# Stick-breaking attention with queries on partitions: sigmoid and a running product by scan in place of softplus and triangular matmuls

## The chip, the cores and the metric

The kernel runs as one program on all 8 NeuronCores of one Trainium2 chip (two dies of four cores). Each core computes 512 of the 4096 tokens of the output. The metric is the device time of the slowest core in microseconds (us). A profile shows one execution; its "span" runs from the first to the last instruction of a core.

## What is computed

One layer, `x + y @ w_out`, in float32, where `y` joins three token mixers fed by `rmsnorm(x) @ w_in`: sliding-window attention (6 heads of 64), an mLSTM (4 heads of 96) and stick-breaking attention (4 heads of 64). The change is in the third:

```
z = einsum('bhqd,bhkd->bhqk', q_blk, kf) * scale
before = key_pos[None, :] < q_pos[:, None]
u = jnp.where(before, jax.nn.log_sigmoid(-z), 0.0)
rem = lax.cumsum(u, axis=3, reverse=True) - u
a = jnp.where(before, jnp.exp(jax.nn.log_sigmoid(z) + rem), 0.0)
return jnp.einsum('bhqk,bhkd->bhqd', a, vf)
```

The weight of a key is therefore sigmoid(z) of that key times the product of (1 - sigmoid(z)) over all later keys that the query may see.

## The kernel before

A core owns four query tiles of 128 tokens: tile j of its own is tile 8j+7 of its view of the sequence. Five stages follow one another, each a block of instruction streams with hand-written semaphores; a stage starts when all engines have left the one before.

1. `project_view` (L149): keys and values of all 4096 tokens for every mixer, in 16 groups of 256 tokens. TensorE multiplies each operand as a high and a low part (three matmuls for one product). The stick-breaking keys `ks` are kept as a high part by ScalarE (L297) and a low part by VectorE (L424), and both go to DRAM (L223). TensorE's PSUM ring waits on `ks_split` (L336).
2. `project_own` (L436): the core's own queries and gates. The stick-breaking queries are split the same way (L558, L635) and rearranged by eight DMAs (`load_queries`, L860).
3. `window_and_states` (L1194): rotary embedding and the mLSTM chunk states. It loads the mLSTM keys and values in segments (L1185); behind the last segment SyncE issues constants and the first four groups of stick-breaking keys and values (L1241 to L1243).
4. `stick` (L909): keys on partitions. A unit is one key tile of 128 keys against up to 512 query columns: 88 units, 8 of four heads x 128 queries, 16 of two heads x 256, 32 of one head x 384 and 32 of one head x 512, from the newest key tile to the oldest. Per unit: TensorE z (L1043, L1044), ScalarE exp and ln (L985, L991), VectorE clamp, cast to a high part and its share of the low part (L1129, L1138, L1141), GpSimd the rest of the low part (L1114), TensorE a triangular matmul for the running sum within the tile, the totals for the carry and the carry itself (L1079, L1086, L1100), ScalarE exp (L999), TensorE weights x values (L1055). ScalarE and VectorE copy the carry (L1010, L1150). Rings of four buffers let TensorE run z two units ahead. The last instruction multiplies the result with a gate (L1158).
5. `local` (L1348): window attention, mLSTM output and the projection by `w_out`. It is untouched but for where its constants and the high parts of `w_out` lie.

Of the kernel before, what the change touches and what calls it, by code (L numbers as in the profile page):

```python
# [148 lines left out]
def project_view(nc, A, gate_raw, h_own, stored, space, first_in):  # L149
# [3 lines left out]
    with ExitStack() as ctx:  # L153
# [39 lines left out]
        with nc.Block() as block:  # L193
            @block.sync
            def _(sp):
# [130 lines left out]
            def _(pe):  # L326
                norm.total(pe, 0)

                def wait_bank(u):
# [106 lines left out]
def project_own(nc, A, own, gate_raw, cols, decay, segments, inputs, stored, first_in):  # L436
# [23 lines left out]
    with ExitStack() as ctx:  # L460
# [1347 lines left out]
```

## Time and profile before

| what | us |
|---|---|
| median of 3 runs | 1113.49 (1112.57 to 1113.6) |
| span of the profiled execution, slowest core (core 3) | 1105.7 |
| spans of the eight cores | 1087.9 to 1105.7 |
| VectorE's first instruction of `stick` | 715.18 |
| VectorE's last instruction of `stick` starts | 979.42 |

The profile gives the span of its execution and not that execution's own device time. The median of the runs lies 7.8 us above the span; those 7.8 us are taken as what lies around the span, before and after the change. In the rows further down, busy time of an engine, mean time of one instruction and the idle time ahead of it with the one that ended it (`<-`) are given. PE is TensorE's matmul, PEld its weight load, DVE VectorE, ACT ScalarE, POOL GpSimd, SPq the DMA issues of SyncE. An fp32 matmul shows as two MATMUL records and two LDWEIGHTS.

### The profile page before, as it was taken

Reading aid. Unit: us, or ns where it says so; the run is one execution under the profiler, and the core shown is the slowest. Engines: PE = TensorE matmul, PEld = TensorE weight load, DVE = VectorE, ACT = ScalarE, POOL = GpSimd, SP = SyncE. Lnnn points to the kernel's source line nnn. Section 1 sums busy time; section 2 is a strip of 40 time slices with the busy share of each in tenths; the row PEclk is TensorE's granted clock in tenths of the full one; section 3 lists DMA queues with packets and bytes.
Section 4 is the critical chain, followed back from the end, with each engine's and each line's share of the span. In section 5 each row is a group of like instructions: output and inputs, shape, how many; then the busy total and the mean of one; then the engine's idle time right before and its main releaser. Section 6 shows DMA issues by size and latency. Waiting matters only on the chain. (4 is left out here: it accounts for less than half of the span.)

```text
span 1105.7 us, 15200 instructions; the slowest of 8 cores (1087.9 to 1105.7 us)
## 1 busy us (share of the span) xinstructions
PE 1005.2 (91%) x6136; PEld 846.1 (77%) x6136; DVE 594.9 (54%) x959; ACT 453.2 (41%) x782; POOL 104.1 (9%) x128
## 2 busy tenths in 40 slices
PE   1779999999999999998999994799999999976977
PEld 1779999999999999998888894687655444435755
DVE  5556556666666655542563204657765666554521
ACT  3423433434333333332435211157766666662220
POOL 0000000000000000000000002123222222211000
PEclk9899999999999999999889996999999999996989
DMA  3522322232222332232224717936321150005110
GB/s 109 181 77 97 124 80 82 96 101 102 84 97 78 124 104 97 96 106 96 87 91 139 190 59 256 227 85 180 97 76 29 29 102 1 1 13 90 45 49 39
DMA packets 60453, 105.38 MB, mean 95 GB/s; under 512 B 9632, under 2 KB 45344, under 8 KB 57824
## 3 DMA queue, kind: packets, MB, share of 16 engines
q1 hardware_dynamic: 60384, 104.42, 31.2%
q8 instruction: 49, 0.80, 0.3%
q14 instruction: 20, 0.16, 0.1%
HBM read 69.73 MB, written 29.16 MB: 89 GB/s over the span
## 5 line engine op out<-in xcount | busy, mean ns | idle before, releaser
L347 PE MATMUL a_chan_ps<-a_h_hi,a_wc_hi 128*128 128x256 f32 x640 | 186.3, 291 | 11.1 <-DVE a_h_lo L141 8.5
L348 PE MATMUL a_chan_ps<-a_h_lo,a_wc_hi 128*128 128x256 f32 x640 | 182.0, 284 | 0.0
L349 PE MATMUL a_chan_ps<-a_h_hi,a_wc_lo 128*128 128x256 f32 x640 | 181.8, 284 | 0.0
L361 PE MATMUL a_tok_ps<-a_wt_hi,a_h_hi 128*128 128x264 f32 (+1 forms) x512 | 160.1, 313 | 7.4 <-DVE a_wt_lo L383 7.3
L362 PE MATMUL a_tok_ps<-a_wt_lo,a_h_hi 128*128 128x264 f32 (+1 forms) x512 | 159.2, 311 | 0.0
L363 PE MATMUL a_tok_ps<-a_wt_hi,a_h_lo 128*128 128x264 f32 (+1 forms) x512 | 159.1, 311 | 0.0
L347 PEld LDWEIGHTS a_chan_ps<-a_h_hi,a_wc_hi 128*128 128x128 f32 x640 | 123.7, 193 | 12.5 <-DVE a_h_lo L141 9.2
L348 PEld LDWEIGHTS a_chan_ps<-a_h_lo,a_wc_hi 128*128 128x128 f32 x640 | 123.8, 193 | 0.4
L349 PEld LDWEIGHTS a_chan_ps<-a_h_hi,a_wc_lo 128*128 128x128 f32 x640 | 123.6, 193 | 0.0
L361 PEld LDWEIGHTS a_tok_ps<-a_wt_hi,a_h_hi 128*128 128x128 f32 x512 | 97.1, 190 | 8.1 <-DVE a_wt_lo L383 7.8
L1129 DVE SCALAR_TENSOR_TENSOR s_e<-s_e,s_z_ps 128x512 f32<-128x512 f32 (+1 forms) x88 | 56.2, 639 | 79.0 <-ACT s_e L991 78.1
L362 PEld LDWEIGHTS a_tok_ps<-a_wt_lo,a_h_hi 128*128 128x128 f32 x512 | 97.2, 190 | 0.0
L363 PEld LDWEIGHTS a_tok_ps<-a_wt_hi,a_h_lo 128*128 128x128 f32 x512 | 96.9, 189 | 0.0
L1114 POOL TENSOR_TENSOR s_sp_lo<-s_e,s_sp_hi 128x192 fp32r<-128x192 f32 (+1 forms) x88 | 73.1, 831 | 206.3 <-DVE s_sp_hi L1138 206.3
L389 DVE COPY a_km_tok<-a_turn_ps 128x768 f32<-128x768 f32 x16 | 15.3, 957 | 141.8 <-PE a_turn_ps L375 141.8
L985 ACT ACTIVATE s_e<-s_z_ps 128x512 f32<-128x512 f32 (+1 forms) x88 | 49.2, 559 | 71.0 <-PE s_z_ps L1044 66.7
L1055 PE MATMUL s_o_ps<-s_a,i_values 128*64 128x128 f32 (+3 forms) x256 | 76.2, 454 | 0.0
L96 DVE TENSOR_REDUCE a_col_sum<-a_squares 128x256 f32<-128x2048 f32 x16 | 61.0, 3810 | 27.1 <-ACT a_squares L89 27.1
L417 DVE SCALAR_TENSOR_TENSOR a_conv<-a_km_raw,a_cw,a_conv 128x256 f32<-128x256 f32 x144 | 69.8, 485 | 5.2
L614 PE MATMUL b_acc<-b_h_hi,b_w_hi 128*128 128x512 f32 (+1 forms) x152 | 59.5, 392 | 4.8 <-DVE b_w_lo L622 4.8
L614 PE MATMUL b_acc<-b_h_lo,b_w_hi 128*128 128x512 f32 (+1 forms) x152 | 58.8, 387 | 0.0
L614 PE MATMUL b_acc<-b_h_hi,b_w_lo 128*128 128x512 f32 (+1 forms) x152 | 58.7, 387 | 0.0
(254 smaller groups left out, 1816.2 us busy)
## 6 DMA issues: line engine op xcount, KB each, us to landing
a_xt<-in_x_view SPq DMA_DIRECT2D x16, 1024.0 KB, 4.9
tok<-a_tok SPq DMA_DIRECT2D x16, 652.0 KB, 3.0
b_w_raw<-in_w_own SPq DMA_DIRECT2D x20, 512.0 KB, 3.5
i_k_space<-ks SPq DMA_DIRECT2D x32, 256.0 KB, 4.3
km<-a_km_tok SPq DMA_DIRECT2D x16, 384.0 KB, 2.7
r_v<-tok SPq DMA_DIRECT2D x3, 1552.0 KB, 15.7
r_km<-km SPq DMA_DIRECT2D x3, 1536.0 KB, 9.6
ks<-a_ks_hi SPq DMA_DIRECT2D x16, 256.0 KB, 2.6
```

Of the source, the lines that this page charges most:

```text
L96: self.nc.vector.tensor_reduce(self.col_sum[:], self.squares[:].rearrange("p k t -> p t k"), AX.X, ALU.add).then_inc(self.summed, 1)
L347: nc.tensor.matmul(out, wc_hi[:, i, k, :], hi[:, k, :], start=(k == 0), stop=False)
L348: nc.tensor.matmul(out, wc_hi[:, i, k, :], lo[:, k, :], start=False, stop=False)
L349: mm = nc.tensor.matmul(out, wc_lo[:, i, k, :], hi[:, k, :], start=False, stop=(k == KC - 1))
L361: nc.tensor.matmul(out, hi[:, k, t], wt_hi[half][:, k, :], start=(k == 0), stop=False)
L362: nc.tensor.matmul(out, hi[:, k, t], wt_lo[half][:, k, :], start=False, stop=False)
L363: mm = nc.tensor.matmul(out, lo[:, k, t], wt_hi[half][:, k, :], start=False, stop=(k == KC - 1))
L417: nc.vector.scalar_tensor_tensor(out=conv[:, m, :], in0=src[:, m, tap:tap + GROUP], scalar=cw[:, m, tap:tap + 1], in1=conv[:, m, :], op0=A ...
L614: mm = nc.tensor.matmul(out, stationary, moving, start=(k == 0 and n == 0), stop=(k == KC - 1 and n == 2))
L1055: mm = nc.tensor.matmul(o_ps[rows, h // 2, c:], values[group % KRING][:, t, h * HEAD:(h + 1) * HEAD], a[b][:, m * w:(m + 1) * w], start=Fa ...
L1114: nc.gpsimd.tensor_tensor(sp_lo[b][:, first], sp_[b][:, first], sp_hi[b][:, first].bitcast(F32), ALU.subtract).then_inc(lo_done, 1)
L1129: mm = nc.vector.scalar_tensor_tensor(out=sp_[b][:, 0:width], in0=e[b][:, 0:width], scalar=LOG_TO, in1=z_ps[:, b, 0:width], op0=ALU.min, o ...
```

## The change

Stick-breaking is rewritten with queries on partitions and keys along the row. A unit is now one own query tile against a block of 512 keys, for a pair of heads: 1024 columns, 40 units (blocks of keys from the newest to the oldest; the first blocks meet one own tile, the last two meet all four). Per unit:

- TensorE: z as two fp32 matmuls with 64 contraction rows each and 512 columns; later eight transposes of 128 x 128 of the weights and eight fp32 matmuls of 128 columns with 64 output rows.
- ScalarE: sigmoid of 1024 columns out of PSUM, and a copy of the 1024 transposed columns out of PSUM.
- VectorE: 1 - sigmoid (tensor_scalar), two running products of 512 columns by `tensor_tensor_scan`, two copies of two columns (the product carried in, and kept); in 8 units also a mask on the newest 128 keys of each head.
- GpSimd: sigmoid x running product, 1024 columns, all of it.

The split of `ks` and of the queries into high and low parts goes, with its VectorE instructions, half of the DRAM writes of `ks` and the eight DMAs of the queries. Three blocks of 512 keys and values are in flight instead of four groups of 256. The fill matmuls of `local` (L1534) read a tile of zeros.

```diff
@@ project_view
-                    sp.wait_ge(ks_split, (g + 1) * KS_BLOCKS)
-                    for part, src in enumerate((ks_hi, ks_lo)):
-                        sp.dma_start(A["ks"][part].rearrange("(b p) t -> p b t", p=P)[:, :, at], src[g % 2][:].bitcast(F32)).then_inc(ks_out[g % 2], 16)
+                    sp.wait_ge(ks_kept, (g + 1) * KS_BLOCKS)
+                    sp.dma_start(A["ks"].rearrange("(b p) t -> p b t", p=P)[:, :, at], ks[g % 2][:]).then_inc(ks_out[g % 2], 16)
...
@@ project_view, ScalarE
-                            act.wait_ge(ks_out[g % 2], 32 * (g // 2))
-                        nc.scalar.activation(ks_hi[g % 2][:, b, :], chan_ps[:, u % 3, 0:GROUP], ACT.Copy).then_inc(ks_hi_done, 1)
+                            act.wait_ge(ks_out[g % 2], 16 * (g // 2))
+                        nc.scalar.activation(ks[g % 2][:, b, :], chan_ps[:, u % 3, 0:GROUP], ACT.Copy).then_inc(ks_kept, 1)
...
@@ project_view, TensorE
-                            pe.wait_ge(ks_split, g * KS_BLOCKS + i - KM_BLOCKS + 1)
+                            pe.wait_ge(ks_kept, g * KS_BLOCKS + i - KM_BLOCKS + 1)
...
@@ project_view, VectorE
-                    for b in range(KS_BLOCKS):
-                        n = g * KS_BLOCKS + b
-                        dve.wait_ge(ks_hi_done, n + 1)
-                        nc.vector.tensor_tensor(ks_lo[g % 2][:, b, :], chan_ps[:, (g * CHAN_BLOCKS + KM_BLOCKS + b) % 3, 0:GROUP],
-                                                ks_hi[g % 2][:, b, :].bitcast(F32), ALU.subtract).then_inc(ks_split, 1)
...
@@ project_own
-                sp.wait_ge(qs_lo_done, 2)
-                inputs.load_queries(sp)
...
-                    if u in (BANKS, BANKS + 1):
-                        pe.wait_ge(qs_lo_done, u - BANKS + 1)
...
@@ StickInputs
+    def load_block(self, queue, i):
+
+        tile, b = (KEY_BLOCKS - 1 - i) * BTILES, i % KEY_RING
+        src = self.A["ks"].rearrange("(m p) t -> p m t", p=P)[:, :, tile * P:(tile + BTILES) * P]
+        queue.dma_start(self.keys[b], src).then_inc(self.kv_in[b], 16)
+        queue.dma_start(self.values[b], self.A["tok"][:, tile:tile + BTILES, VS_AT:]).then_inc(self.kv_in[b], 16)
+
+    def load_consts(self, queue):
+        for dst, src in ((self.before, "before"), (self.ident, "ident")):
...
@@ stick (lines taken out are left out here)
+    units = [(i, j, m) for i in range(KEY_BLOCKS) for j in range(OWN) if 2 * j + 1 >= KEY_BLOCKS - 1 - i for m in range(PAIRS)]
     UNITS = len(units)
     units_through = lambda i: sum(1 for u in units if u[0] <= i)
+    first_of_block = {units_through(i - 1): i for i in range(KEY_BLOCKS)}
+    newest = lambda n: 2 * units[n][1] + 1 == KEY_BLOCKS - 1 - units[n][0]
+    N = KEY_BLOCK
+    ZR, BR, RR, TR, WR, AR = 2, 3, 2, 2, 2, 2
+    zs, y, qs = own["zs"], own["y"], own["qs"]
     with ExitStack() as ctx:
         sb, ps, sem = allocator(nc, ctx, "s_")
+        keys, values, before, ident, const_in, kv_in = inputs.keys, inputs.values, inputs.before, inputs.ident, inputs.const_in, inputs.kv_in
+        beta = [sb(f"beta{b}", [P, 2, N]) for b in range(BR)]
+        rest = [sb(f"rest{b}", [P, 2, N]) for b in range(RR)]
+        left = [sb(f"left{b}", [P, 2, N + 2]) for b in range(TR)]
+        weight = [sb(f"weight{b}", [P, 2, N]) for b in range(WR)]
+        turned = [sb(f"turned{b}", [P, 2, BTILES, P]) for b in range(AR)]
+        carry, zero = sb("carry", [P, OWN * PAIRS, 2]), sb("zero", [P, N])
+        z_ps, t_ps, o_ps = ps("z_ps", [P, ZR * 2, N]), ps("t_ps", [P, 2, BTILES, P]), ps("o_ps", [P, PAIRS, OWN_TOKENS])
         with nc.Block() as block:
             @block.sync
             def _(sp):
+                k = 0
+                for i in range(KEY_RING, KEY_BLOCKS):
+                    sp.wait_ge(z_done, units_through(i - KEY_RING))
+                    sp.wait_ge(av_done, units_through(i - KEY_RING))
+                    inputs.load_block(sp, i)
+                    while k < min(KC, 2 * (i - KEY_RING + 1)):
+                        sp.dma_start(w_out[:, k, :], A["w_out"][:, k, :]).then_inc(w_out_in, 16)
+                        k += 1
                 heads.load_heads(sp)
                 heads.load_rows(sp, 0)
             @block.scalar
             def _(act):
+                act.preload_act_table_set("sigmoid_and_others")
+                act.wait_ge(zero_set, 1)
+                nc.scalar.activation(inputs.warm[:], zero[:], ACT.Copy).then_inc(warm_set, 1)
+                def take(n):
+                    if n < UNITS:
+                        z = n % ZR * 2
                         act.wait_ge(z_done, n + 1)
+                        if n >= BR:
+                            act.wait_ge(weighed, n - BR + 1)
+                        nc.scalar.activation(beta[n % BR][:], z_ps[:, z:z + 2, :], ACT.Sigmoid).then_inc(beta_done, 1)
+                def keep_turned(n):
+                    act.wait_ge(turn_done, n + 1)
+                    if n >= AR:
+                        act.wait_ge(av_done, n - AR + 1)
+                    nc.scalar.activation(turned[n % AR][:], t_ps[:], ACT.Copy).then_inc(turned_kept, 1)
+                take(0)
+                take(1)
+                for s in range(UNITS):
+                    take(s + 2)
+                    keep_turned(s)
             @block.tensor
             def _(pe):
+                pe.wait_ge(zero_set, 1)
+                for m in range(PAIRS):
+                    nc.tensor.matmul(o_ps[:, m, :], zero[:, 0:P], zero[:], start=True, stop=True)
                 def z(n):
                     if n < UNITS:
+                        i, j, m = units[n]
+                        if n in first_of_block:
+                            pe.wait_ge(kv_in[i % KEY_RING], 32 * (i // KEY_RING + 1))
+                        if n >= ZR:
+                            pe.wait_ge(beta_done, n - ZR + 1)
+                        for h in range(2):
+                            at = slice(h * HEAD, (h + 1) * HEAD)
+                            mm = nc.tensor.matmul(z_ps[:, n % ZR * 2 + h, :], qs[at, m, j * P:(j + 1) * P], keys[i % KEY_RING][at, m, :], start=True, stop=True)
                         mm.then_inc(z_done, 1)
+                def turn(n):
+                    pe.wait_ge(weighed, n + 1)
+                    if n:
+                        pe.wait_ge(turned_kept, n)
+                    else:
+                        pe.wait_ge(const_in, 32)
+                    for h in range(2):
+                        for c in range(BTILES):
+                            mm = nc.tensor.transpose(t_ps[:, h, c, :], weight[n % WR][:, h, c * P:(c + 1) * P], ident[:])
+                    mm.then_inc(turn_done, 1)
                 def output(n):
+                    i, j, m = units[n]
+                    pe.wait_ge(turned_kept, n + 1)
+                    for c in range(BTILES):
+                        for h in range(2):
+                            at = (2 * m + h) * HEAD
+                            mm = nc.tensor.matmul(o_ps[h * HEAD:(h + 1) * HEAD, m, j * P:(j + 1) * P], values[i % KEY_RING][:, c, at:at + HEAD],
+                                                  turned[n % AR][:, h, c, :], start=False, stop=True, skip_group_check=True)
+                    mm.then_inc(av_done, 1)
                 z(0)
                 z(1)
                 for s in range(UNITS):
                     z(s + 2)
+                    turn(s)
+                    if s:
+                        output(s - 1)
                 output(UNITS - 1)
             @block.gpsimd
             def _(pool):
+                nc.gpsimd.memset(zero[:], 0.0).then_inc(zero_set, 1)
                 for n in range(UNITS):
+                    pool.wait_ge(scanned, 2 * (n + 1))
+                    if n >= WR:
+                        pool.wait_ge(turn_done, n - WR + 1)
+                    nc.gpsimd.tensor_tensor(weight[n % WR][:], beta[n % BR][:], left[n % TR][:, :, 1:N + 1], ALU.mult).then_inc(weighed, 1)
             @block.vector
             def _(dve):
+                dve.wait_ge(const_in, 32)
                 masks = [0]
+                def prepare(n):
                     if n < UNITS:
+                        i, j, m = units[n]
+                        dve.wait_ge(beta_done, n + 1)
+                        if newest(n):
+                            at = beta[n % BR][:, :, N - P:]
+                            nc.vector.tensor_tensor(at, at, before[:].unsqueeze(1).to_broadcast([P, 2, P]), ALU.mult).then_inc(masked, 1)
                             masks[0] += 1
                             dve.wait_ge(masked, masks[0])
+                        nc.vector.tensor_scalar(rest[n % RR][:], beta[n % BR][:], -1.0, 1.0, ALU.mult, ALU.add).then_inc(rest_done, 1)
+                        if n >= TR:
+                            dve.wait_ge(weighed, n - TR + 1)
+                        last = left[n % TR][:, :, N:N + 1]
+                        if newest(n):
+                            nc.vector.memset(last, 1.0).then_inc(last_set, 1)
+                        else:
+                            dve.wait_ge(carry_done, carried[n])
+                            nc.vector.tensor_copy(last, carry[:, j * PAIRS + m, :].unsqueeze(2)).then_inc(last_set, 1)
+                carried = {n: units.index((units[n][0] - 1, *units[n][1:])) + 1 for n in range(UNITS) if not newest(n)}
+                prepare(0)
+                for n in range(UNITS):
+                    i, j, m = units[n]
+                    dve.wait_ge(rest_done, n + 1)
+                    dve.wait_ge(last_set, n + 1)
+                    t = left[n % TR]
+                    for h in range(2):
+                        nc.vector.tensor_tensor_scan(t[:, h, 0:N][:, ::-1], rest[n % RR][:, h, ::-1], zero[:], t[:, h, N:N + 1], ALU.mult, ALU.add).then_inc(scanned, 1)
+                    prepare(n + 1)
+                    dve.wait_ge(scanned, 2 * (n + 1))
+                    nc.vector.tensor_copy(carry[:, j * PAIRS + m, :].unsqueeze(2), t[:, :, 0:1]).then_inc(carry_done, 1)
...
@@ window_and_states
-                inputs.load_first(sp)
-                for g in range(2, KEY_RING):
-                    inputs.load_group(sp, g)
+                inputs.load_consts(sp)
+                for i in range(KEY_RING):
+                    inputs.load_block(sp, i)
...
@@ local
-                        nc.tensor.matmul(out_ps[:], rounded[:, 0, :], rounded[:, 0:4, :].rearrange("p a b -> p (a b)"), start=True, stop=True)
+                        nc.tensor.matmul(out_ps[:], warm[:, 0:P], warm[:], start=True, stop=True)
```

## Rows read from the trace of the kernel before

**Rows 1.** Windows of core 3: stretch, length, busy times, granted clock, DMA share, GB/s.
```profile
0.00:520.80 520.80, 481.52 (x3584) 478.27 (x3584) 301.48 (x432) 190.31 (x270) 7.34 (x24) 0.99 0.29 100
520.80:665.60 144.80, 138.86 (x712) 120.81 (x712) 52.20 (x81) 51.62 (x80) 0.00 (x0) 0.94 0.40 119
665.60:715.20 49.60, 31.23 (x266) 29.71 (x266) 28.57 (x34) 6.95 (x13) 12.67 (x8) 0.79 0.87 249
715.20:980.90 265.70, 261.79 (x1082) 143.89 (x1082) 166.32 (x331) 170.01 (x320) 73.11 (x88) 0.99 0.26 65
980.90:1105.70 124.80, 91.81 (x492) 73.39 (x492) 46.33 (x82) 34.33 (x101) 10.97 (x8) 0.85 0.24 52
...
715.00:720.00 5.00, 3.67 (x15) 3.34 (x16) 0.69 (x1) 2.36 (x3) 0.00 (x0) 0.68 1.10 224
```
The busy times stand in the order PE, PEld, DVE, ACT, POOL.

**Rows 2.** Timeline of `stick`: the first matmul of two units of 512 columns.
```profile
914.08 0.51 PE L1043 MATMUL s_z_ps<-i_q_space,i_k_space 128*128 128x512 f32 x1
...
917.30 0.50 PE L1043 MATMUL s_z_ps<-i_q_space,i_k_space 128*128 128x512 f32 x1
```

**Rows 3.** Timeline: VectorE's first instruction of `stick`, and its last.
```profile
715.18 0.69 DVE L1120 TENSOR_TENSOR k_qk<-i_q_space 128x512 f32<-128x512 f32 x1 [0.32 <-PEq L1232]
...
979.42 1.22 DVE L1158 TENSOR_TENSOR k_h_own<-s_o_ps,k_zs 128x1024 f32<-128x1024 f32 x1 [4.15 <-PE s_o_ps L1055]
```

**Rows 4.** Groups by line and shape: count, busy us, mean ns of one, idle before.
```profile
L985 ACT ACTIVATE s_e<-s_z_ps 128x512 f32<-128x512 f32 x56 | 33.4, 597 | 45.4 <-PE s_z_ps L1044 41.0 <-PE s_z_ps L1041 4.1
L1138 DVE CAST s_sp_hi<-s_e 128x512 fp32r<-128x512 f32 x56 | 23.9, 427 | 1.9
L1138 DVE CAST s_sp_hi<-s_e 128x384 fp32r<-128x384 f32 x32 | 11.5, 360 | 1.1
```

**Rows 5.** Scans, mask and memset, by line: ns min/median/max, first and last start.
```profile
L774 DVE TENSOR_TENSOR_SCAN k_h_own<-k_h_own x1: 425/425/425, 552.8 to 552.8; 128x128 f32<-128x128 f32 x1
L789 DVE TENSOR_TENSOR_SCAN k_h_own<-k_h_own,b_late x4: 181/182/207, 560.9 to 561.3; 1x32 f32<-1x32 f32 x4
L1135 DVE TENSOR_TENSOR s_e<-s_e,i_before x11: 291/291/692, 721.9 to 884.4; 128x128 f32<-128x128 f32 x8, 128x256 f32<-128x256 f32 x2, 128x512 f32<-128x512 f32 x1
L251 POOL MEMSET a_tok<- x2: 1184/1184/1184, 0.9 to 2.0; 128x1304 f32 x2
```

**Rows 6.** Timeline, GpSimd and VectorE side by side in `window_and_states`.
```profile
687.93 1.48 POOL L1271 TENSOR_TENSOR r_km<-r_km,k_cols 128x768 f32<-128x768 f32 x1
689.37 2.35 POOL L1276 TENSOR_TENSOR r_rot<-k_qk,r_rope 128x1024 f32<-128x1024 f32 x1
691.68 2.33 POOL L1276 TENSOR_TENSOR r_rot<-k_qk,r_rope 128x1024 f32<-128x1024 f32 x1
692.28 2.54 DVE L1311 TENSOR_TENSOR r_km<-r_km,k_cols 128x768 f32<-128x768 f32 x1 [12.87 <-DMA r_v<-tok]
```

**Rows 7.** Timeline in `local`, and GpSimd's line L1430 where it ran alone.
```profile
1022.99 1.28 DVE L1591 TENSOR_TENSOR l_y_lo<-k_h_own,l_y_hi 128x1024 fp32r<-128x1024 f32 x1
1023.14 2.27 POOL L1430 TENSOR_TENSOR j_wq<-j_wq,j_mq 96x512 f32<-96x512 f32 x1
1024.19 1.25 DVE L1646 TENSOR_TENSOR l_small<-l_small 128x6 f32<-128x6 f32 x1
...
L1430 POOL TENSOR_TENSOR l_wq<-l_wq,j_mq x2: 1257/1258/1260, 1001.7 to 1060.0; 96x512 f32<-96x512 f32 x2
```

**Rows 8.** TensorE's pieces: timeline of `stick`, then the chain of waits in `local`.
```profile
730.05 1.05 PE L1094 MATMUL s_c_ps<-s_e,i_raw 128*128 128x128 f32 x8
731.26 0.66 PE L1055 MATMUL s_o_ps<-s_a,i_values 128*64 128x128 f32 x8
...
1070.38 0.43 PE l_out_ps L1528
...
1075.68 0.34 PE l_pt_ps L1560 x3
...
1080.49 0.24 PE l_out_ps L1528
```

More of the change, by code:

```diff
@@ L876, in load_first @@
-    def load_first(self, queue):
-        for dst, src in ((self.raw, "stick_const"), (self.before, "before"), (self.hidden, "hidden"), (self.ident, "ident")):
+        self.space = sb("space", [P, KEY_RING * BLOCK_FLOATS], F32R)
+        self.keys, self.values = [], []
+        for b in range(KEY_RING):
+            at = b * BLOCK_FLOATS
+            self.keys.append(self.space[:, at:at + PAIRS * KEY_BLOCK].bitcast(F32).rearrange("p (m t) -> p m t", m=PAIRS))
+            self.values.append(self.space[:, at + PAIRS * KEY_BLOCK:at + BLOCK_FLOATS].bitcast(F32).rearrange("p (c w) -> p c w", c=BTILES))
@@ new lines, in allocate @@
+        self.warm = sb("warm", [P, KEY_BLOCK], F32R)
+        self.before, self.ident = (sb(n, [P, P]) for n in ("before", "ident"))
+    def weight_parts(self):
+        return [self.space[:, k * D_MODEL:(k + 1) * D_MODEL] for k in range(WEIGHT_ROOM)]
+    def load_block(self, queue, i):
[3 more added lines that the diff above has]
+        queue.dma_start(self.values[b], self.A["tok"][:, tile:tile + BTILES, VS_AT:]).then_inc(self.kv_in[b], 16)
@@ L929, in stick @@
     UNITS = len(units)
-    narrow = lambda n: n < 0 or len(units[n][1]) == H
     units_through = lambda i: sum(1 for u in units if u[0] <= i)
-    copies = [(n, i, slice(heads.start // 2, (heads.stop + 1) // 2)) for n, (i, heads, _, _) in enumerate(units) if heads.stop % 2 == 0 and i < TILES - 1]
-    copy_after = {n: at for at, (n, _, _) in enumerate(copies)}
-    copy_of = {(i, k): at for at, (_, i, pairs) in enumerate(copies) for k in range(pairs.start, pairs.stop)}
+    first_of_block = {units_through(i - 1): i for i in range(KEY_BLOCKS)}
@@ L1047, in output @@
-                def output(n):
-                    if 0 <= n < UNITS:
-                        i, heads, c, _ = units[n]
-                        b, w, _ = size(n)
-                        group, t = i // KGROUP, KGROUP - 1 - i % KGROUP
-                        pe.wait_ge(weighed, n + 1)
-                        for m, h in enumerate(heads):
-                            rows = slice(h % 2 * HEAD, (h % 2 + 1) * HEAD)
-                            mm = nc.tensor.matmul(o_ps[rows, h // 2, c:], values[group % KRING][:, t, h * HEAD:(h + 1) * HEAD], a[b][:, m * w:(m + 1) * w],
-                                                  start=False, stop=True, skip_group_check=True)
-                        mm.then_inc(av_done, 1)
@@ L1345, in _, with local @@
                 update_state(3)
-def local(nc, A, own, cols, snap, heads, ident, rounded, later, w_out, w_hi, w_lo, w_out_in):
+def local(nc, A, own, cols, snap, heads, ident, warm, later, w_out, w_hi, w_lo, w_out_in):
     H, D, E = ML_HEADS, ML_DIM, ML_DIM + 1
@@ L1712, in build @@
             heads = LocalInputs(nc, late, A, own["qk"][:].rearrange("p h d -> p (h d)")[:, 0:ML_HEADS * P])
+            rest = late.enter_context(nc.sbuf_tensor("k_w_out_rest", [P, KC - WEIGHT_ROOM, D_MODEL], F32R))
             with nc.sbuf_tensor("k_w_out", [P, KC, D_MODEL], F32) as w_out:
                 stick(nc, A, own, inputs, w_out, w_out_in, heads)
-            w_out_hi = inputs.weight_parts()
+            w_out_hi = inputs.weight_parts() + [rest[:, k, :] for k in range(KC - WEIGHT_ROOM)]
             with nc.sbuf_tensor("k_w_out_lo", [P, KC, D_MODEL], F32R) as w_out_lo:
-                local(nc, A, own, cols, snap, heads, inputs.ident, inputs.rounded, inputs.raw[:, 0, :], w_out, w_out_hi, w_out_lo, w_out_in)
+                local(nc, A, own, cols, snap, heads, inputs.ident, inputs.warm, inputs.before[:], w_out, w_out_hi, w_out_lo, w_out_in)
 def ranges(*parts):
@@ L1725 @@
 PAIRED = [h * HEAD for h in (0, 3, 1, 4, 2, 5)]
-def stick_constants():
-    c = np.zeros((P, 6, P), np.float32)
-    c[:, 0, :] = -np.tril(np.ones((P, P)))
-    for h in range(2):
-        c[:, 1 + h, [h, 32 + h]] = 1
-        c[[h, 32 + h], 3 + h, :] = -1
-    return c
 def shared_arrays(norm_g, w_in, w_out, q_norm_g, k_norm_g, sinks, conv_w, conv_b, gate_b, mlstm_norm_g):
```

243 lines of the change are left out of this document (24 added, 219 removed).

## The prediction

> **What bounds the kernel now.** I read the windows by stage first [rows 1]: of 1105.7 us `stick` takes 265.7, and TensorE is busy in 261.8 of them, VectorE and ScalarE in 166 and 170, GpSimd in 73. The timeline then shows one unit of 512 columns from its first matmul to that of the next [rows 2]: 3.22 us, with every engine but TensorE idle for part of it. TensorE, and the loop of waits through it, sets the pace. The two projection stages are TensorE's as well: 481.5 of 520.8 and 138.9 of 144.8 us. `stick` runs from 715.18 to its last multiply at 979.42 [rows 3].
>
> **Outside `stick` I cost the change at nothing.** The low parts of `ks` and of the queries are 34 VectorE instructions, beside a TensorE that is busy almost throughout; VectorE itself is busy for only 301 of 521 and 52 of 145 us [rows 1]. TensorE's own matmuls there stay. If that cover were gone, each would still be no longer than the 0.69 us of 512 columns [rows 3], 34 of them below 24 us in all. SyncE issues 16 fewer DMAs in the first stage and eight fewer in the second, and behind the last segment 8 in place of 16; these start after the segment that the stage's end waits for, and the first block must land only when z starts, some 5 us into `stick`. TensorE's next wait there, on the copies of the `km` blocks, doesn't move. Bounds -1 to +1 us, taken 0. `local`, 124.8 us, keeps its work.
>
> **`stick`, per unit of 1024 columns, 40 units.** *ScalarE:* 512 columns out of PSUM take 597 ns [rows 4], so sigmoid and copy of 1024 are at most 1.2 us each, 2.4 in all.
> *GpSimd:* 1024 columns with two inputs took 2.35 and 2.33 [rows 6]. At the rate of the 768 columns in 1.48 it would be 1.97. I take 2.33, from the same size.
> *VectorE:* the cast, 427 and 360 ns for 512 and 384 columns [rows 4], runs at 0.52 ns a column on 0.16 fixed; 1 - sigmoid from SBUF to SBUF should run like it: 0.69 us. The scan is seen once with 128 partitions, 128 columns in 425 ns [rows 5]; with 0.16 fixed that is 2.06 ns a column, 1.22 us for 512. The scans of 32 columns bound it above: (425 - 182)/96 = 2.5 ns a column, 1.45 us. I take 1.22, as the other row has one partition. Two copies of two columns: 0.16 fixed and a wait, 0.19. An instruction that waits for nothing starts 0.08 before the end of the one ahead (1024.19 against 1024.27 [rows 7]). VectorE alone: 2.36 + 0.61 + 0.38 = 3.35 us.
> *TensorE:* an fp32 matmul shows as two records. Eight records of 128 columns are 1.05 us; eight of L1055, whose heads alternate between output halves, 0.66 [rows 8], so the halves overlap. Sixteen such: about 1.0. Eight transposes at 0.34 for three: 0.9. z is four records of 512 columns at (1.05 - 0.27)/7 x 4 = 0.45: 1.8, or 1.3 if the second head, on other rows, starts under the first. Together 3.2 to 3.7; I take 3.4.
>
> **What decides: VectorE and GpSimd take turns.** VectorE's two-input instruction of 768 columns starts at 692.28 under GpSimd's, which ends at 694.01, and ends at 694.82, 0.81 us later, just its columns [rows 6]. GpSimd's 512 columns, 1.26 us alone, took 2.27 because VectorE's L1591 ran to 1024.27; and VectorE's six columns then took 1.25 and ended with GpSimd at 1025.4 [rows 7]. In the change each large VectorE instruction has two SBUF inputs (scan, mask) or is of the cast's fast kind. No row shows a scan against GpSimd. Bounds: it excludes GpSimd throughout, or it doesn't at all and a unit costs 3.4. The nearest rows are two-input VectorE instructions, so I take turns throughout.
> The Trainium skill, "SBUF — State Buffer", section "Who interferes with whom", makes this an exclusive lock, held for the whole instruction, between GpSimd's reads and a VectorE instruction with two SBUF inputs or in a two-port mode. By it the unit is the serial sum; by a port that is shared, it would be 3.4 us.
>
> **The sum.** Unit: GpSimd from the end of 1 - sigmoid 2.2; the copy that it held up 0.05; the other copy 0.19; scans 0.03 + 1.14 + 1.22; 1 - sigmoid 0.61: 5.45 us. ScalarE (2.4) and TensorE (3.4) lie under it: z runs two units ahead, and the weights of unit n want only the transposes of n-2. I add 0.1 for TensorE at its lower clock at times: 5.55.
> Start: 715.2; memset of zeros, 512 columns at 1184 ns for 1304 [rows 5], 0.5; two fp32 matmuls of zeros 1.8 and z(0) 1.3, at the clock of 0.68 that 715 to 720 shows [rows 1], 4.5; sigmoid 1.1; mask 0.45; 1 - sigmoid 0.7; so the first scan at 722.5. Then 39 x 5.55 = 216.5, and seven further masks of 256 columns, between 291 ns for 128 and 692 for 512 [rows 5], 0.45 each, 3.2. The last unit is open: scans 2.4, weights 2.4, transposes 1.0, copy 1.2, output 1.1, 8.1 in all. The last multiply starts at 950.3, against 979.42: 29.1 us less. The span becomes 1105.7 - 29.1 = 1076.6; the median of the runs lies 7.8 above the span now, so 1084.4. I predict 1084.5.
>
> **Rivals.**
> (a) *Scans and GpSimd run together.* A unit costs TensorE's 3.4: 40 x 2.15 = 86 us less, 998. For it: at 2.06 ns a column the scan may leave its ports idle every second cycle. Against: rows 6 and 7 show whole instructions held. 0.07.
> (b) *TensorE at its lower clock becomes the bound, and the kernel is slower.* Its place is TensorE's stream per unit: it waits for the weights, works for 3.4 us, waits again, busy for some 60% instead of 98%. In `window_and_states`, busy 63%, the granted clock averaged 0.79 [rows 1]; the two levels are 1.2 and 2.4 GHz, and at the lower L1528 takes 0.43 instead of 0.24 [rows 8]. At 0.79 a unit needs 3.4/0.79 = 4.3 us and stays hidden; held at 1.2 GHz it needs 6.8: 720 + 40 x 6.8 = 992, 12 us later than now, 1126. It begins to decide below a mean clock of 3.4/5.45 = 0.62, and costs time from 6.5 us a unit. 0.14.
> (c) *The scan is dearer:* 1.45 us, 0.46 more a unit, 18 us: 1103. 0.13.
> (d) *A cheaper turn:* the two small copies don't wait for GpSimd and fit under it (0.25), and it runs at the rate of its 768 columns (0.35): 24 us less, 1060. 0.08.
> The forecast has 0.58.
>
> **How the numbers follow.** About 0.2% is what a measurement of this kernel tells from no change. Slower is most of (b), 0.12; the same, a rim of (b), 0.03; faster the rest, 0.85. The range of 8 in 10 reaches over (c), to just short of (d) below and into (b) above: 1062 to 1117. Outside lie (a), half of (b) and part of (d).
>
> **What would show it.** Right: GpSimd's multiply lasts 2.8 us or so, as it waits for 1 - sigmoid; the first small copy after that takes about 2 us; scans 1.2; one unit every 5.5 us; TensorE idle for a third of the time, waiting for GpSimd. (a): 2.35 flat, with scans under it. (b): a clock near 0.5, GpSimd waiting for transposes. (c): scans of 1.4. (d): small copies of 0.17 under GpSimd. Wrong besides: another stage that moves by over 2 us.

## The result and the profile after

| | before | after |
|---|---|---|
| median of the runs, us | 1113.03 (1110.88 to 1113.6, 4 runs) | 1070.45 (1069.58 to 1071.35, 4 runs) |
| span of the slowest core (core 3 in both), us | 1105.7 | 1068.4 |
| `stick`: its start to the start of its last multiply, core 3 | 715.18 to 979.42, 264.2 | 715.17 to 934.17, 219.0 |
| `local` from there to the end, core 3 | 126.3 | 134.2 |

The time is 0.9624 of before, 95% interval 0.9607 to 0.9641: 42.6 us less, where 29 were forecast. The mechanism was the one forecast, with a unit of 5.2 instead of 5.55 us. Some executions fall in a slower state, with a lower granted clock on the cores of a die; the ratios in this text leave them out.

The windows of the changed kernel by stage answer to [rows 1] (columns as there):

```profile
0.00:520.80 520.80, 482.21 (x3584) 479.10 (x3584) 291.12 (x401) 191.46 (x271) 7.34 (x24) 0.99 0.27 93
520.80:665.60 144.80, 138.61 (x737) 121.31 (x738) 54.69 (x84) 53.84 (x80) 0.00 (x0) 0.97 0.33 102
665.60:715.17 49.57, 27.96 (x244) 26.45 (x242) 24.87 (x29) 3.56 (x11) 12.65 (x8) 0.79 0.87 266
715.17:935.50 220.33, 158.89 (x1124) 102.62 (x1124) 208.16 (x209) 83.73 (x82) 99.57 (x41) 0.84 0.18 53
935.50:1068.40 132.90, 91.12 (x492) 73.47 (x492) 47.09 (x82) 34.29 (x101) 10.84 (x8) 0.82 0.23 49
```

`stick` still begins at 715.2, so everything ahead of it cost nothing. Inside it the sides have changed: TensorE was busy in 262 of 266 us, now in 159 of 220; VectorE is in 208. TensorE's granted clock fell from 0.99 to 0.84. But 208 us of "busy" VectorE are not 208 us of work, as one unit of the timeline shows (start, duration, engine, line, operation; in brackets the idle time before it and what ended that):

```profile
818.65 0.67 DVE L1018 TENSOR_SCALAR s_rest<-s_beta 128x1024 f32<-128x1024 f32 x1
818.81 2.53 POOL L1001 TENSOR_TENSOR s_weight<-s_beta,s_left 128x1024 f32<-128x1024 f32 x1 [2.67 <-DVE s_left L1035]
819.23 2.13 DVE L1026 COPY s_left<-s_carry 128x2 f32<-128x2 f32 x1
821.28 0.16 DVE L1038 COPY s_carry<-s_left 128x2 f32<-128x2 f32 x1
821.40 1.09 PE L973 MATMUL s_t_ps<-i_ident,s_weight 128*128 128x128 f32 x8 [0.42 <-POOL s_weight L1001]
821.47 2.46 DVE L1035 TENSOR_TENSOR_SCAN s_left<-s_rest,s_left,s_zero 128x512 f32<-128x512 f32 x2
823.85 0.67 DVE L1018 TENSOR_SCALAR s_rest<-s_beta 128x1024 f32<-128x1024 f32 x1
824.01 2.53 POOL L1001 TENSOR_TENSOR s_weight<-s_beta,s_left 128x1024 f32<-128x1024 f32 x1 [2.67 <-DVE s_left L1035]
```

L1018 is 1 - sigmoid, L1001 the weights, L1026 and L1038 the copies of two columns, L1035 the two scans. The period is 5.20 us (818.65 to 823.85). Two columns take 2.13 us in L1026 and 0.16 in L1038: L1026 begins under GpSimd's multiply and ends with it (821.36 against 821.34). Laid end to end: GpSimd 2.02 from the end of 1 - sigmoid, 0.02 until the held copy ends, 0.11, the scans 2.46, and 0.59 until 1 - sigmoid ends: 5.20. TensorE waits 0.42 for the weights even here, and 59.0 us in all:

```profile
L1001 POOL TENSOR_TENSOR s_weight<-s_beta,s_left 128x1024 f32<-128x1024 f32 x40 | 99.0, 2476 | 116.0 <-DVE s_left L1035 116.0
L973 PE MATMUL s_t_ps<-i_ident,s_weight 128*128 128x128 f32 x320 | 54.2, 324 | 59.0 <-POOL s_weight L1001 59.0
L1035 DVE TENSOR_TENSOR_SCAN s_left<-s_rest,s_left,s_zero 128x512 f32<-128x512 f32 x80 | 98.4, 1272 | 1.5
L1026 DVE COPY s_left<-s_carry 128x2 f32<-128x2 f32 x32 | 68.4, 2138 | 0.0
```

These are groups of the page: busy us, mean ns of one, idle time before and its releaser. VectorE's idle time is 1.5 us before 80 scans, so by its busy share it looks like the only bound; 68.4 us of that share are 64 columns of copies, which stand still for all but some 0.16 us each.

In seven of the eight units with a mask the order is the other way round: the mask comes first, GpSimd starts ahead of 1 - sigmoid, and it is 1 - sigmoid that stands, 2.54 us instead of 0.67, and ends here 0.55 behind GpSimd (726.60 against 726.05). So the one that starts later is the one that waits:

```profile
723.79 2.26 POOL L1001 TENSOR_TENSOR s_weight<-s_beta,s_left 128x1024 f32<-128x1024 f32 x1 [8.10 <-DVE s_left L1035]
724.06 2.54 DVE L1018 TENSOR_SCALAR s_rest<-s_beta 128x1024 f32<-128x1024 f32 x1
```

### The profile page after: what moved, and what is told of

Same layout as the page of the kernel before. It is cut to its first block and busy times, and to the rows that moved or that the text cites. A ratio compares the mean times of both kernels' runs of the same rounds, so it can differ in the third digit from the quotient of the medians.

```text
span 1068.4 us, 14722 instructions; the slowest of 8 cores (1044.7 to 1068.4 us)
## 1 busy us (share of the span) xinstructions
PE 898.8 (84%) x6178; PEld 802.9 (75%) x6178; DVE 625.9 (59%) x803; ACT 366.9 (34%) x544; POOL 130.4 (12%) x81
## 5 line engine op out<-in xcount | busy, mean ns | idle before, releaser
L349 PEld LDWEIGHTS a_chan_ps<-a_h_lo,a_wc_hi 128*128 128x128 f32 x640 | 124.4, 194 | 0.4
L973 PEld LDWEIGHTS s_t_ps<-i_ident,s_weight 128*128 128x128 f32 x320 | 42.3, 164 | 95.2 <-POOL s_weight L1001 95.2
L1001 POOL TENSOR_TENSOR s_weight<-s_beta,s_left 128x1024 f32<-128x1024 f32 x40 | 99.0, 2476 | 116.0 <-DVE s_left L1035 116.0
L973 PE MATMUL s_t_ps<-i_ident,s_weight 128*128 128x128 f32 x320 | 54.2, 324 | 59.0 <-POOL s_weight L1001 59.0
L1035 DVE TENSOR_TENSOR_SCAN s_left<-s_rest,s_left,s_zero 128x512 f32<-128x512 f32 x80 | 98.4, 1272 | 1.5
L1026 DVE COPY s_left<-s_carry 128x2 f32<-128x2 f32 x32 | 68.4, 2138 | 0.0
L255 POOL COPY k_gate_raw<-a_tok 128x16 f32<-128x16 f32 x16 | 4.7, 291 | 509.9 <-ACT a_tok L318 509.9
L940 ACT ACTIVATE s_turned<-s_t_ps 128x1024 f32<-128x1024 f32 x40 | 41.0, 1024 | 75.0 <-PE s_t_ps L973 74.9
```

The lines of the kernel that those rows point to most:

```text
L349: nc.tensor.matmul(out, wc_hi[:, i, k, :], lo[:, k, :], start=False, stop=False)
L973: mm = nc.tensor.transpose(t_ps[:, h, c, :], weight[n % WR][:, h, c * P:(c + 1) * P], ident[:])
L1001: nc.gpsimd.tensor_tensor(weight[n % WR][:], beta[n % BR][:], left[n % TR][:, :, 1:N + 1], ALU.mult).then_inc(weighed, 1)
L1026: nc.vector.tensor_copy(last, carry[:, j * PAIRS + m, :].unsqueeze(2)).then_inc(last_set, 1)
L1035: nc.vector.tensor_tensor_scan(t[:, h, 0:N][:, ::-1], rest[n % RR][:, h, ::-1], zero[:], t[:, h, N:N + 1], ALU.mult, ALU.add).then_inc(sca ...
```

## The experiments

Theory: VectorE and GpSimd exclude each other, and a unit is the sum of both. Rivals: TensorE and its lower clock, or the loop of waits, sets the unit. "Of before" below is the ratio to the kernel before, timed on the same chip between the runs of each experiment, where it took 1109 to 1112 us. The length of a unit is read from the timeline shown, in units without a mask (5.20 us in the changed kernel). Where an average is given, it is the time from a core's first scan to the first of the last unit's, divided by 39, with the masks within (5.25).

**1. The weights on VectorE** (GpSimd's loop empty):

```diff
+                    dve.wait_ge(scanned, 2 * (n + 1))
+                    if n >= WR:
+                        dve.wait_ge(turn_done, n - WR + 1)
+                    nc.vector.tensor_tensor(weight[n % WR][:], beta[n % BR][:], t[:, :, 1:N + 1], ALU.mult).then_inc(weighed, 1)
                     prepare(n + 1)
```

> The weights' multiply of 1024 columns moves from GpSimd to VectorE, right behind the two scans; nothing else changes. Turns theory (VectorE and GpSimd exclude each other, so a unit of 5.20 us is the sum of both): GpSimd's share of the unit, about 2.0 us behind 1 - sigmoid, goes and VectorE gets 1.22 us (the last multiply of stick has the same size); unit 2.46 + 1.22 + 0.61 + two small copies 0.35 = 4.65 us, 40 x 0.55 = 22 us less than the changed kernel, 1048. Rival 1, the loop of waits through TensorE at a granted clock of 0.7 to 0.8 sets the unit: no gain, 1070 or a little above. Rival 2, GpSimd runs freely beside VectorE and VectorE's own waits on it set the pace: VectorE gets 1.22 us more work and the unit is longer than 5.2.

Measured: 1039.7 us, 0.937 of before (0.935 to 0.939), where 1048 were expected. The timeline of it, one unit:

```profile
822.28 0.16 DVE L1021 COPY s_left<-s_carry 128x2 f32<-128x2 f32 x1
822.35 0.16 DVE L1036 COPY s_carry<-s_left 128x2 f32<-128x2 f32 x1
822.55 2.46 DVE L1030 TENSOR_TENSOR_SCAN s_left<-s_rest,s_left,s_zero 128x512 f32<-128x512 f32 x2
825.04 1.22 DVE L1034 TENSOR_TENSOR s_weight<-s_beta,s_left 128x1024 f32<-128x1024 f32 x1
826.18 0.69 DVE L1013 TENSOR_SCALAR s_rest<-s_beta 128x1024 f32<-128x1024 f32 x1
827.05 2.46 DVE L1030 TENSOR_TENSOR_SCAN s_left<-s_rest,s_left,s_zero 128x512 f32<-128x512 f32 x2
```

Giving VectorE 1.22 us more work made the unit 0.70 us shorter, 4.50 instead of 5.20 (4.65 expected; average 4.59), and the copy of two columns is back at 0.16. The second rival is out: a freely running GpSimd would have made the unit longer. The first is not out by this run alone, as the weights now also come earlier for TensorE, and its granted clock rose too, from 0.85 to 1.00 in the middle of `stick` (experiment 7 has the changed kernel's row):

```profile
780.00:860.00 80.00, 55.31 (x490) 35.35 (x492) 78.67 (x110) 35.24 (x36) 0.00 (x0) 1.00 0.25 66
```

Experiments 7 and 8 take the two apart.

**2. 1 - sigmoid by ScalarE**, as sigmoid(-z), in the units without a mask, with three buffers for it instead of two:

```diff
+                            nc.scalar.activation(rest[n % RR][:], z_ps[:, z:z + 2, :], ACT.Sigmoid, scale=-1.0)
+                            nc.scalar.activation(beta[n % BR][:], z_ps[:, z:z + 2, :], ACT.Sigmoid).then_inc(beta_done, 1)
```

> 1 - sigmoid of the units without a mask is written by ScalarE as sigmoid(-z) out of PSUM into the same kind of tile (three instead of two), so VectorE loses 0.67 us in 32 of 40 units and ScalarE gains 1.02. Turns theory: the 0.67 us lie in the serial sum, of which some 0.16 had run ahead of GpSimd's start; unit 4.6 to 4.75 us, 32 x 0.5 = 16 us less than the changed kernel, 1055. Rival, TensorE or the loop of waits sets the unit: no change, 1070 +- 2.

Measured: 1047.0 us, 0.944 of before (0.942 to 0.946), where 1055 were expected. Timeline:

```profile
823.54 2.17 POOL L1007 TENSOR_TENSOR s_weight<-s_beta,s_left 128x1024 f32<-128x1024 f32 x1 [2.34 <-DVE s_left L1043]
823.58 4.39 DVE L1043 TENSOR_TENSOR_SCAN s_left<-s_rest,s_left,s_zero 128x512 f32<-128x512 f32 x2
827.90 0.14 DVE L1033 COPY s_left<-s_carry 128x2 f32<-128x2 f32 x1
828.01 0.17 DVE L1046 COPY s_carry<-s_left 128x2 f32<-128x2 f32 x1
828.05 2.17 POOL L1007 TENSOR_TENSOR s_weight<-s_beta,s_left 128x1024 f32<-128x1024 f32 x1 [2.33 <-DVE s_left L1043]
```

Here the scans themselves meet GpSimd, which no row of before showed: the pair starts 0.04 behind it and takes 4.39 us instead of 2.46, while GpSimd's instruction takes 2.17 flat. The scans wait for GpSimd to end: the pair ends 2.26 behind it. The unit is 4.51 (4.6 to 4.75 expected; average 4.64); the 0.69 us gained are VectorE's whole instruction of 0.67.

**3. 1 - sigmoid into PSUM**, over z, by the same VectorE instruction; z(n+2) then waits for the scans of n:

```diff
-                        nc.vector.tensor_scalar(rest[n % RR][:], beta[n % BR][:], -1.0, 1.0, ALU.mult, ALU.add).then_inc(rest_done, 1)
+                        nc.vector.tensor_scalar(z_ps[:, n % ZR * 2:n % ZR * 2 + 2, :], beta[n % BR][:], -1.0, 1.0, ALU.mult, ALU.add).then_inc(rest_done, 1)
```

> VectorE writes 1 - sigmoid over z in PSUM instead of into SBUF; the same instructions on the same engines, but the scan now has one large input in SBUF (zeros) and one in PSUM. z of unit n+2 waits for the scans of n. If only an instruction with two SBUF inputs (or 1 - sigmoid from SBUF to SBUF at 0.6 ns a column) excludes GpSimd: scans run beside GpSimd, unit = VectorE's 2.46 + 1.1 (1 - sigmoid at one column in 1.04 ns) + 0.35 = 3.9 us, 52 us less than the changed kernel, 1018. Rival, every VectorE instruction of this size excludes GpSimd: unit 5.2 + 0.45 = 5.65, 18 us more, 1088. Rival, GpSimd is held by its own waits on TensorE: no change in its 2.5 us.

Measured: 1051.9 us, 0.948 of before (0.945 to 0.951), between the two expectations. Timeline:

```profile
824.72 1.21 DVE L1018 TENSOR_SCALAR s_z_ps<-s_beta 128x1024 f32<-128x1024 f32 x1
824.88 2.17 POOL L1001 TENSOR_TENSOR s_weight<-s_beta,s_left 128x1024 f32<-128x1024 f32 x1 [2.67 <-DVE s_left L1035]
825.83 1.24 DVE L1026 COPY s_left<-s_carry 128x2 f32<-128x2 f32 x1
826.99 0.16 DVE L1038 COPY s_carry<-s_left 128x2 f32<-128x2 f32 x1
827.18 2.46 DVE L1035 TENSOR_TENSOR_SCAN s_left<-s_z_ps,s_left,s_zero 128x512 f32<-128x512 f32 x2
829.55 1.21 DVE L1018 TENSOR_SCALAR s_z_ps<-s_beta 128x1024 f32<-128x1024 f32 x1
```

1 - sigmoid takes 1.21 instead of 0.67, but runs wholly beside GpSimd, whose 2.53 us are 2.17. Yet the unit is 4.83 (average 4.82), not 3.9: the copy of two columns, from SBUF to SBUF, still stands until GpSimd ends (827.05), and the scans stand in the queue behind it. My expectation had priced that copy at 0.16. The run says nothing yet of the scans, which come too late to meet GpSimd.

**4. The same as 3, with both small copies on GpSimd** (the scan starts from the carry itself):

```diff
-                            nc.vector.tensor_copy(last, carry[:, j * PAIRS + m, :].unsqueeze(2)).then_inc(last_set, 1)
+                        nc.gpsimd.tensor_copy(last, carry[:, j * PAIRS + m, :].unsqueeze(2)).then_inc(last_set, 1)
...
+                    nc.gpsimd.tensor_copy(carry[:, j * PAIRS + m, :].unsqueeze(2), left[n % TR][:, :, 0:1]).then_inc(carry_done, 1)
```

> VectorE writes 1 - sigmoid over z in PSUM, and GpSimd takes both copies of two columns (the scan starts from the carry itself). In the run with 1 - sigmoid in PSUM alone, 1 - sigmoid ran beside GpSimd and the copy of two columns behind it ended only with GpSimd, so the copy of SBUF to SBUF should be what still excludes GpSimd. Theory: with no such VectorE instruction left nothing takes turns; VectorE 2.46 + 1.15 = 3.65 us a unit sets it, against 4.81: 45 us less than that run, 0.91 of the kernel before. Rival, the scan excludes GpSimd even with one operand in PSUM and only came too late to show it: scan held under GpSimd's 2.17, unit 4.8.

Measured: 1017.5 us, 0.914 of before (0.910 to 0.918). Timeline:

```profile
803.01 1.21 DVE L1028 TENSOR_SCALAR s_z_ps<-s_beta 128x1024 f32<-128x1024 f32 x1
803.18 2.17 POOL L1010 TENSOR_TENSOR s_weight<-s_beta,s_left 128x1024 f32<-128x1024 f32 x1 [1.19 <-DVE s_left L1040]
804.26 2.46 DVE L1040 TENSOR_TENSOR_SCAN s_left<-s_z_ps,s_carry,s_zero 128x512 f32<-128x512 f32 x2
805.30 0.18 POOL L1011 COPY s_carry<-s_left 128x2 f32<-128x2 f32 x1
806.63 1.21 DVE L1028 TENSOR_SCALAR s_z_ps<-s_beta 128x1024 f32<-128x1024 f32 x1
```

The scans run from 804.26 beside GpSimd's multiply, which ends at 805.35, and both take just their own time, 2.46 and 2.17. The unit is 3.62 (3.65 expected; average 3.67 to 3.81 by core), VectorE's 1.21 and 2.46 less an overlap. The scan excludes GpSimd with two large inputs in SBUF and not with one of them in PSUM.

**5. 1 - sigmoid into PSUM by ScalarE**, the small copies on VectorE, and 6. the same with them on GpSimd:

```diff
+                            nc.scalar.activation(z_ps[:, z:z + 2, :], z_ps[:, z:z + 2, :], ACT.Sigmoid, scale=-1.0).then_inc(turned_rest, 1)
```

> As the run with 1 - sigmoid in PSUM, but ScalarE writes it there (sigmoid(-z) over z) for the units without a mask. If only two SBUF inputs exclude GpSimd: VectorE 2.46 + 0.35 = 2.8 us a unit, GpSimd 2.35, ScalarE 3.1, TensorE 3.3 at full clock and up to 4.9 at the lower one; unit 3.6 us, 64 us less than the changed kernel, 1006, and TensorE the next bound. If every VectorE instruction excludes GpSimd: 4.7 us a unit, as with 1 - sigmoid by ScalarE into SBUF, 1055.

> ScalarE writes 1 - sigmoid over z in PSUM for the units without a mask, and GpSimd takes both small copies. VectorE 2.5 us a unit, GpSimd 2.17 and two small copies 2.6, ScalarE 3.1, TensorE 3.3 at full clock and up to 4.9 at the lower. If nothing takes turns: 3.4 us a unit against 3.72 with the copies on VectorE, 12 us less, 0.905 of the kernel before. Rival, TensorE at its lower clock then is the bound: above 3.7.

Measured: 0.915 of before (0.907 to 0.922), from two executions of 1009.1 and 1020.5 us where 1006 was expected, and 0.911 (0.908 to 0.915), 1013.4 us, where 0.905 was expected. `stick` is 159 to 169 and 152 to 162 us long by core, and the average unit 3.71 to 3.91 and 3.53 to 3.79, where 3.6 and 3.4 were expected. Between the two times lie 0.4%, within their intervals, where 1.1% were expected.

Experiment 5 gives the pair that answers to experiment 2, with nearly the same start behind GpSimd, 0.08 us instead of 0.04, and 1 - sigmoid in PSUM instead of SBUF:

```profile
799.81 2.17 POOL L1004 TENSOR_TENSOR s_weight<-s_beta,s_left 128x1024 f32<-128x1024 f32 x1 [2.66 <-DVE s_left L1042]
799.89 2.46 DVE L1042 TENSOR_TENSOR_SCAN s_left<-s_z_ps,s_left,s_zero 128x512 f32<-128x512 f32 x2
```

The two scans take 2.46 us, against 4.39 with the operand in SBUF. None of the 80 scans of this core takes more than 1.28 us; in experiment 2 the first of the held pairs takes up to 3.22.

Experiment 6 is 5% under the changed kernel, but no longer held by one thing. TensorE's pieces in one stretch of its timeline:

```profile
775.91 1.13 PE L966 MATMUL s_z_ps<-i_space,k_qs 64*128 64x512 f32 x4
776.97 1.09 PE L977 MATMUL s_t_ps<-i_ident,s_weight 128*128 128x128 f32 x8
777.99 1.09 PE L986 MATMUL s_o_ps<-s_turned,i_space 128*64 128x128 f32 x16
779.01 1.13 PE L966 MATMUL s_z_ps<-i_space,k_qs 64*128 64x512 f32 x4
```

z, transposes and output follow one another without a gap, 3.10 us for a unit at the full clock. Elsewhere in it VectorE waits 18.5 us for ScalarE's sigmoid(-z), and once TensorE stands for 6.0 us at an output matmul (1 to 8 us on the other cores where it shows), with nothing in the profile that it waited for. The cause of that gap stays open.

**7 and 8. Matmuls without a use ahead of z**, four and twelve a unit (the twelve shown); z then overwrites what they wrote:

```diff
+                        for _ in range(12 if n >= ZR else 0):
+                            nc.tensor.matmul(z_ps[:, n % ZR * 2, :], inputs.warm[:, 0:P], inputs.warm[:], start=True, stop=True)
```

> Four matmuls of 512 fp32r columns with no use are put ahead of z in each unit (into the bank that z then overwrites), 0.24 us each at the full clock. Turns theory: TensorE sits idle 59.0 us in 39 units, 1.5 each, in front of the transposes, so 0.96 us more is hidden: a unit stays 5.2 us, the time that of the changed kernel within 3 us (some 0.961 of the kernel before), though the granted clock in stick may rise from 0.84. Rival, TensorE and its clock set the unit: with the added 0.96 us it is longer by about that, 35 us in all, unless a higher clock gives some of it back.

> The same with twelve such matmuls, 2.9 us a unit: more than TensorE's idle time. Turns theory: TensorE becomes the bound at 1.1 + 1.1 + 1.1 + 2.9 and small waits, 6.3 us a unit at full clock, 44 us above the changed kernel; that sizes TensorE's slack at 1.5 to 1.9 us a unit. Rival, TensorE was the bound already: 2.9 us more a unit, 116 us.

Measured: with four, 0.9619 of before (0.960 to 0.964), where the changed kernel had 0.9624; with twelve, 0.988 (0.985 to 0.991). The windows of `stick`'s middle, the changed kernel first:

```profile
780.00:860.00 80.00, 59.37 (x434) 38.53 (x434) 79.32 (x81) 31.22 (x31) 36.91 (x15) 0.85 0.26 66
```

With four such matmuls:

```profile
780.00:860.00 80.00, 65.87 (x487) 40.76 (x485) 79.31 (x81) 30.74 (x30) 37.70 (x16) 1.00 0.27 73
```

The granted clock rose from 0.85 to 1.00, VectorE's busy time is the same to 0.01 us, and so is the average unit, 5.25 on every core: neither TensorE's work nor its clock is on the path. With twelve, TensorE runs without a gap:

```profile
829.15 3.04 PE L961 MATMUL s_z_ps<-i_warm 128*128 128x512 f32 x12
832.12 1.13 PE L964 MATMUL s_z_ps<-i_space,k_qs 64*128 64x512 f32 x4
833.18 1.09 PE L975 MATMUL s_t_ps<-i_ident,s_weight 128*128 128x128 f32 x8
834.20 1.09 PE L984 MATMUL s_o_ps<-s_turned,i_space 128*64 128x128 f32 x16
835.23 3.04 PE L961 MATMUL s_z_ps<-i_warm 128*128 128x512 f32 x12
```

It is 6.08 us from one unit to the next (average 5.93; 6.3 expected), of which 2.97 are the twelve: TensorE's own 3.11 leave 2.1 us of slack in a unit of 5.20 at the full clock, more than the 1.5 to 1.9 expected. At the clock that the changed kernel had, 0.84, they are 3.7, and the slack 1.5, as its 59.0 us of waits over 39 units say. Had TensorE or the loop through it set the unit before, the twelve would have added their 2.97 us to it, and not 0.88. With these two runs the first rival is out.

**9 to 11. `local`.** On core 3 it had become 7.9 us longer, which no step of the prediction allowed. The changed kernel and the kernel before once more, and the changed kernel with the keys' DRAM room as before, so that `rows` and the other tensors lie at their old places:

```diff
-    for name, shape in (("ks", (W_KS, SEQ)), ("tok", (P, TILES, TOK)), ("km", (P, TILES, W_KM)), ("rows", (2 * ML_HEADS, SEQ)),
+    for name, shape in (("ks", (2, W_KS, SEQ)), ("tok", (P, TILES, TOK)), ("km", (P, TILES, W_KM)), ("rows", (2 * ML_HEADS, SEQ)),
```

> The changed kernel once more, for a second look at local, which was 134.2 us on core 3 against 126.3 before, and 128.2 against 123.6 in the mean of the eight cores. If that is the scatter of its transfers from one execution to the next: some other mean, between 122 and 130. If the change lengthened it: again 127 to 130. The time: 0.962 of the kernel before.

> The changed kernel with the DRAM room of the keys as large as it was (two parts, the second never written), so that the tensors behind it, rows among them, lie where they lay. If their place in DRAM made the transfers of rows in local slower: local's mean over the cores falls from 128 to some 124 and the time by about 4 us. Rival, place has nothing to do with it: the same local and time as the changed kernel beside it.

> The kernel before once more, for its local alone: 123.6 us in the mean of the cores in the first profile. If local scatters from execution to execution, it will be off that by 2 us or more; if the change lengthened it, it stays at 122 to 125.

Measured: 0.9622 of before (0.960 to 0.964) and 0.962 (0.960 to 0.964). `local`, from its start to the end of each core, in the mean of the eight cores and its range:

| execution | mean | range |
|---|---|---|
| before, first | 123.6 | 119.5 to 128.3 |
| before, again | 125.2 | 118.0 to 128.8 |
| after, first | 128.2 | 118.6 to 134.2 |
| after, again | 124.3 | 119.5 to 129.0 |
| after, old places in DRAM | 126.1 | 118.7 to 134.8 |

In the second executions the changed kernel lies under the kernel before. `local` scatters by up to 16 us between the cores of one execution, and by 4 in the mean from one execution to the next; the place in DRAM shows no effect. For the kernel before the scatter came out smaller than expected, 1.6 us between the two executions instead of 2 or more. Over all, the means are 124.4 for its two executions and 126.2 for the three behind the change, so that a lengthening of a microsecond or two is not excluded, only one of 7.9. In experiments 4, 5 and 6, which do not touch `local` either, the mean is 132.3, 121.6 and 128.0, so differences of 1% between their times are no measure of their units. Part of the scatter sits in the transfers of `local`: in the first profile, the wait that the broadcast `l_wq<-rows` ends

```profile
958.18 1.26 POOL L1309 TENSOR_TENSOR l_arg<-l_arg,i_before 128x512 f32<-128x512 f32 x1 [14.93 <-DMA l_wq<-rows]
```

ends 24.0 us behind the last multiply of `stick`. By core this lies between 17.2 and 24.0 us there, 17.2 and 22.5 before. These 6.8 us are less than half of the 15.6 us between the shortest and the longest `local` there. Where the rest lies, and why one core's transfers are slow and another's are not, stays open.

## Why the prediction was right, and where it was off

**Outside `stick`, nothing: held, within the scatter.** `project_view`, `project_own` and `window_and_states` end where they ended. `local` "keeps its work", but its length is not a constant: 7.9 us more on the core and in the execution profiled. The prediction named another stage that moves by over 2 us as a sign of being wrong, and in that execution the sign was there. It was not repeated in the next, so it tells nothing of the change; as a sign it was set finer than the scatter of the stage.

**VectorE and GpSimd take turns: held, and now shown with the scan.** Experiment 2 has it directly, experiment 5 takes it away by the place of one operand alone, and experiments 1, 3 and 4 do so in three more ways. The Trainium skill, "SBUF — State Buffer", section "Who interferes with whom", exempts a VectorE instruction with one SBUF input that is in no two-port mode. The traces agree: scans with one operand in PSUM (2.46 us beside GpSimd's 2.17), 1 - sigmoid into PSUM at 1.21 us beside GpSimd's 2.17 (from SBUF to SBUF it takes 0.67), and, on the other side, the two-column copy from SBUF to SBUF that takes 1.24 in experiment 3, until GpSimd has ended. Rival (a) had the overlap right as a possibility, and its reason wrong: in experiment 2 the scan's slow rate frees nothing, in experiment 5 the place of an operand does.

**The sum of a unit: 5.55 forecast, 5.20 measured**, and the terms that missed are GpSimd's, the small copies and the surcharge for the clock:

| term | forecast | measured |
|---|---|---|
| GpSimd behind 1 - sigmoid | 2.2 | 2.02 |
| held copy, other copy | 0.24 | 0.13 |
| scans | 2.39 | 2.46 |
| 1 - sigmoid | 0.61 | 0.59 |
| TensorE's clock | 0.1 | 0 |

GpSimd alone takes 2.17 for the 1024 columns, not the 2.33 and 2.35 of [rows 6]; by its 768 columns at 1.48 it would have been 1.97. The truth lay about midway, and I chose the end that was nearest in size. The forecast terms give 5.54, which the prediction rounded up. The clock did fall, to 0.84 in `stick`, and cost nothing, as experiment 7 shows by giving it back. The two other terms, the first scan at 721.25 (forecast 722.5) and the open last unit, 8.1 us from its scans to the last multiply (926.06 to 934.17, forecast 8.1), were good.

**The way from 1084.5 to 1070.45, in part luck.** `stick` is 219.0 us where 235.1 were forecast (715.2 to 950.3): 16.1 less. Of that 39 x 0.35 = 13.7 are the unit, 1.2 the start, and 1.2 the masks and what else is not in every unit (from the first scan to the last unit's 204.8 us, 2.0 above 39 x 5.20, where 3.2 were forecast). `local` on core 3 gave 7.9 back. And the median lies 2.0 above the span, not 7.8: 5.8 less. -16.1 + 7.9 - 5.8 = -14.0. That `stick`'s miss of 16.1 shows as 14.0 in the time is luck: the scatter of `local` and what I added around the span happened to cancel most of each other. I had carried the 7.8 over as fixed, although it set the median of some executions against the span of another. Within one execution it is 1.8 us after (1070.17 against 1068.4) and 1.9 in the second execution of the kernel before (1112.27 against 1110.4).

**TensorE's 3.4: over-sized, without effect.** It is 3.1 at the full clock: z takes 1.06 of it rather than 1.3 to 1.8 (so the two heads, on different rows, overlap more than I had allowed), transposes 1.02 and output 1.03. **Rival (b)** had its condition half met, a granted clock of 0.84 and not below 0.62; its place, TensorE's stream, had 1.5 us to spare even so. **(c)** is out, a scan being 1.29 us at most. **(d)** had about half of its 0.35 us on GpSimd's rate, and nothing of its 0.25 on the copy, which was held as forecast.

## What to carry to other kernels

When two engines look like one chain although no semaphore says so, look for the shortest instruction: two columns in 2.1 us are a clock that shows who is waiting for whom. Before counting on overlap between VectorE and GpSimd, ask of each VectorE instruction, the smallest copies too, whether it reads two large operands in SBUF or goes from SBUF to SBUF, as the copies and 1 - sigmoid do; both kinds took turns with GpSimd here. Moving one operand to PSUM and two tiny copies to the other engine was worth more here (5%) than moving the large multiply (3%). And what lies around a span, or a stage full of broadcast transfers, is a scatter to be read from several executions, not a constant.

## What the runs showed of the hardware

- A copy of 2 columns from SBUF to SBUF stands behind GpSimd's whole instruction (2138 ns in the mean of 32; 163 where GpSimd had no work, in experiment 1) just as 1 - sigmoid of 1024 columns does (2.54 us instead of 0.67 where GpSimd had started first), and holds everything queued behind it.
- A pair of scans of 512 columns takes 2.46 us whether its operand lies in SBUF or in PSUM, but started right behind GpSimd's multiply it takes 4.39 with the operand in SBUF and 2.46 with it in PSUM; 1 - sigmoid of 1024 columns takes 0.67 us into SBUF and 1.21 into PSUM.
- With four more matmuls of 512 columns in a unit of 5.2 us the granted clock of the middle of `stick` was 1.00 instead of 0.85. It was 1.00 as well in experiment 1, with no matmul added and a unit of 4.5 us.
